# Rotation tables of a state-space scan: who builds them, and in what order the powers of C come

**Profile.** How to read it: one execution, slowest core, us unless ns; L and a number is a source line. 1 busy time by engine, 2 the same in 40 slices (tenths; PEclk the granted TensorE clock), 3 DMA queues, 4 the chain that set the end, 5 groups by cost and what they waited for, 6 DMA issues and landing times.

```text
span 1528.7 us, 29929 instructions
## 1 busy us (share of the span) xinstructions
PE 1372.0 (90%) x11330; PEld 1318.8 (86%) x11330; DVE 802.5 (52%) x1349; ACT 463.1 (30%) x1016; POOL 832.1 (54%) x760
## 2 busy tenths in 40 slices
PE   3248679989999999999989896899999999999998
PEld 2236559989999999999889894599999999999998
DVE  7988882244555555122277566554555555312253
ACT  2135442123343333210124116723343333220021
POOL 4899304645656656546445434454665665655552
PEclk9658789989999999999989997999999999999999
DMA  5010014322233233232653340032323223323231
GB/s 129 4 27 16 13 32 100 92 74 70 82 87 91 82 93 100 85 91 84 105 130 85 75 131 1 2 96 72 92 82 91 87 82 94 101 84 96 75 97 62
DMA packets 233793, 118.14 MB, mean 77 GB/s; under 512 B 34203, under 2 KB 232686, under 8 KB 233658
## 3 DMA queue, kind: packets, MB, share of 16 engines
q1 hardware_dynamic: 223958, 107.31, 25.1%
q10 hardware_dynamic: 9764, 9.84, 3.3%
HBM read 110.84 MB, written 6.09 MB: 76 GB/s over the span
## 4 chain that ended last, share of the span: by engine, by line
PE 76%; DVE 4%; ACT 2%; issue 2%; POOL 1%; ACTq 1%; DMA 0%; DVEq 0%; POOLq 0%
PE ACC L772 53%; PE MI L772 10%; PE SS L772 8%; PE MI L631 2%; POOL PB L604 1%; DVE RSTD L1707 1%; DVE WK L1959 1%; ACTq L1451 1%; PE SS L740 1%; PE SS L941 0%; DVE PB L2019 0%; DVE NL L1570 0%; PE SS L745 0%; PE SS L1059 0%; ACT PTR L1117 0%
## 5 line engine op out<-in xcount | busy, mean ns | idle before, releaser
L772 PE MATMUL ACC<-NH,SPL 128*128 128x272 f32 x2688 | 462.1, 291 | 5.6 <-DVE NL L1570 4.9
L578 POOL TENSOR_TENSOR SPL<-RAW,SPL 128x1024 fp32r<-128x1024 f32 (+2 forms) x172 | 451.2, 2623 | 14.3
L772 PEld LDWEIGHTS ACC<-NH,SPL 128*128 128x128 f32 x2688 | 385.9, 190 | 7.6 <-issue 6.6
L575 POOL TENSOR_TENSOR TIC<-EPSB 128x1 f32<-128x1 f32 x172 | 35.1, 204 | 581.0 <-PE ACC L772 415.0
L772 PE MATMUL ACC<-NL,SPL 128*128 128x272 f32 x1344 | 279.3, 289 | 0.0
L772 PE MATMUL ACC<-AH,SPL 128*128 128x272 f32 x1408 | 237.6, 289 | 0.0
L772 PEld LDWEIGHTS ACC<-NL,SPL 128*128 128x128 f32 x1344 | 213.4, 191 | 0.0
L772 PEld LDWEIGHTS ACC<-AH,SPL 128*128 128x128 f32 x1408 | 198.9, 188 | 0.2
L576 POOL TENSOR_SCALAR SPL<-RAW 128x1024 fp32r<-128x1024 f32 (+2 forms) x172 | 194.1, 1129 | 0.0
L772 PE MATMUL ACC<-AL,SPL 128*128 128x272 f32 x704 | 145.3, 287 | 0.0
L1570 DVE SCALAR_TENSOR_TENSOR ACC<-WK,CP,ACC 128x560 f32<-128x560 f32 x88 | 70.9, 805 | 96.4 <-ACT ACC L1117 90.0
(11 more groups left out here) (312 smaller groups left out, 2049.3 us busy)
## 6 DMA issues: line engine op xcount, KB each, us to landing
RAW<-in_w_up_dram SPq DMA_DIRECT2D x88, 512.0 KB
RAW<-in_w_down_dram SPq DMA_DIRECT2D x32, 704.0 KB
RAW<-in_w_glu_dram SPq DMA_DIRECT2D x16, 512.0 KB
RAW<-in_w_ple_gate_dram SPq DMA_DIRECT2D x16, 512.0 KB
RAW<-in_w_q_dram SPq DMA_DIRECT2D x16, 256.0 KB
RAW<-in_w_o_dram SPq DMA_DIRECT2D x32, 128.0 KB
UZ<-U SPq DMA_DIRECT2D x128, 17.0 KB, 1.8
XS<-in_x_prompt_dram SPq DMA_DIRECT2D x4, 512.0 KB, 4.9
```

Of the source, the lines that this page charges most:

```text
L575: PIN.tensor_tensor(TIC[:], EPSB[:], EPSB[:], ALU.add)
L578: PIN.tensor_tensor(lo, RAW[:, u, 0:kt, :], hi.bitcast(F32), ALU.subtract).then_inc(sem("split_done"), 1)
L772: last = mm(out[:, h, :], SPL[:, u, w, w0 + k, :], x[:, k0 + k, HT * h:HT * h + HT], start=start and k == 0 and n == 0, stop=stop and k == ...
```

**Starting point.**

| what | before |
|---|---|
| time, median of 3 | 1528.34 us |
| the profiled execution's own time | 1530.46 us |
| its span | 1528.7 us |
| TensorE matmul busy | 1372.0 us (90%) |
| VectorE busy | 802.5 us (52%) |
| GpSimd busy | 832.1 us (54%) |
| first turn of the scan begins | 90.59 us |
| GpSimd: first power of C begins | 22.22 us |
| GpSimd: quarters of the table end | 73.5, 112.2, 133.6, 156.5 us |
| GpSimd: first two weight strips split | 156.6 to 165.8 us |

**Computes.**

```python
dt = jnp.exp(log_dt)[:, None]
mag, ang = jnp.exp(lr * dt), li * dt
ab_re, ab_im = mag * jnp.cos(ang), mag * jnp.sin(ang)      # one complex factor a per state
...
bu_re = jnp.einsum('nlgc,gpc->nlgp', ug, bb_re)            # 64 groups of 16 channels, 64 states each
...
_, _, h_re, h_im = lax.associative_scan(_complex_affine_combine, (a_re, a_im, bu_re, bu_im), axis=1)
y = (jnp.einsum('nlgp,gcp->nlgc', h_re, c_re) - jnp.einsum('nlgp,gcp->nlgc', h_im, c_im))
```

**Modification.** The tables move from GpSimd to VectorE, in front of all eight turns and behind `U`; the operations and their sizes are the same. GpSimd makes powers 1 to 4 of C one after the other, clears its tiles, and goes on to the weight strips. The semaphore `turns_in` and the copy that raised it are gone.

```diff
--- before.py
+++ after.py
@@ -528,24 +528,7 @@
                     chain.link(PIN.tensor_tensor(tab[1], CAC[:, i, 1], wide(A_IM - o), ALU.mult))
                     chain.link(PIN.tensor_tensor(CAC[:, i + 1, o], tab[0], tab[1], (ALU.subtract, ALU.add)[o]))
 
-            def turns(g):
-
-                pairs = slice(8 * g, 8 * g + 8)
-                for lv in range(7):
-                    m = 2 ** lv
-                    for r in range(2):
-                        by = PR[:, TURNS + 3 * lv + r:TURNS + 3 * lv + r + 2, pairs].unsqueeze(3).to_broadcast([P, 2, 8, m])
-                        last = PIN.tensor_tensor(TB[:, r, :, :, 0:m],
-                                                 EROT[:, r, pairs, 0:m].unsqueeze(1).to_broadcast([P, 2, 8, m]), by, ALU.mult)
-                    chain.link(last)
-                    PIN.tensor_tensor(EROT[:, 0, pairs, m:2 * m], TB[:, 0, 0, :, 0:m], TB[:, 1, 0, :, 0:m], ALU.subtract)
-                    last = PIN.tensor_tensor(EROT[:, 1, pairs, m:2 * m], TB[:, 0, 1, :, 0:m], TB[:, 1, 1, :, 0:m], ALU.add)
-                    if lv < 6:
-                        chain.link(last)
-                last.then_inc(sem("turns_ready"), 1)
-                pool.wait_ge(sem("turns_ready"), g + 1)
-
-            for i in range(2):
+            for i in range(4):
                 more_c(i, (TAB[:, 0, :], TAB[:, 1, :]))
             PIN.memset(TAB[:, 0, 0:1], 0.0).then_inc(sem("tab_free"), 1)
 
@@ -553,16 +536,8 @@
             for t in (PBD, CBD, C0BD):
                 PIN.memset(t[:], 0.0)
             PIN.memset(KM[:], 0.0).then_inc(sem("zeros_set"), 1)
-            pool.wait_ge(sem("turns_in"), 1)
-            PIN.memset(EROT[:, 0, :, 0:1], 1.0)
-            chain.link(PIN.memset(EROT[:, 1, :, 0:1], 0.0))
-            turns(0)
-            tb = TB[:].rearrange("p a o q c -> p (a o) (q c)")
-            for i in range(2, 4):
-                more_c(i, (tb[:, 0, :], tb[:, 1, :]))
             PIN.memset(TIC[:], 0.0).then_inc(sem("ca_ready"), 1)
-            for g in range(1, PAIRS // 8):
-                turns(g)
+            pool.wait_ge(sem("ca_ready"), 1)
 
             def split(name, i, u, kt, count):
                 n = i * 2 + strip_of(name, u)
@@ -1673,7 +1648,6 @@
                 T(pr(t), pr(X4), pr(X5), S_)
                 T(pr(t + 2), pr(X4), pr(X5), S_)
                 link(T(pr(t + 1), pr(X6), pr(X6), A_))
-            cp(pr(X0), pr(X4)).then_inc(sem("turns_in"), 1)
 
 
             dve.wait_ge(sem("b_in"), 32)
@@ -1713,6 +1687,28 @@
                     VEC[:, V_GMIX + m:V_GMIX + m + 1], RSTD[:].rearrange("p (c i) -> p c i", i=STEPS),
                     M_, M_).then_inc(sem("u_ready"), 1)
 
+
+            def turns(g):
+
+                pairs = slice(8 * g, 8 * g + 8)
+                for lv in range(7):
+                    m = 2 ** lv
+                    for r in range(2):
+                        by = PR[:, TURNS + 3 * lv + r:TURNS + 3 * lv + r + 2, pairs].unsqueeze(3).to_broadcast([P, 2, 8, m])
+                        last = T(TB[:, r, :, :, 0:m],
+                                                 EROT[:, r, pairs, 0:m].unsqueeze(1).to_broadcast([P, 2, 8, m]), by, ALU.mult)
+                    link(last)
+                    T(EROT[:, 0, pairs, m:2 * m], TB[:, 0, 0, :, 0:m], TB[:, 1, 0, :, 0:m], ALU.subtract)
+                    last = T(EROT[:, 1, pairs, m:2 * m], TB[:, 0, 1, :, 0:m], TB[:, 1, 1, :, 0:m], ALU.add)
+                    if lv < 6:
+                        link(last)
+                last.then_inc(sem("turns_ready"), 1)
+                dve.wait_ge(sem("turns_ready"), g + 1)
+
+            nc.vector.memset(EROT[:, 0, :, 0:1], 1.0)
+            link(nc.vector.memset(EROT[:, 1, :, 0:1], 0.0))
+            for g in range(PAIRS // 8):
+                turns(g)
 
             dve.wait_ge(sem("h0_done"), 2)
             dve.wait_ge(sem("tab_free"), 1)
```

**Estimate beforehand.** One serial chain bounds this stretch: VectorE's set-up, eight turns, then the GLU. First turn 90.6 + 40 + 10 - 8 - 3 + 5, about 134 us; net 43 - 22, about 20 us later: 1547 us, 1538 to 1556.

**Effect.** Slower: a run takes 1.6% more time than it did.

The changed kernel took 1551.37 us (median of four, 1551.0 to 1551.55) against 1526.90 us for the kernel before (median of four, 1524.92 to 1529.1): 24.5 us more, ratio 1.0156 with a 95% interval of 1.0143 to 1.0168. The profiled execution took 1551.55 us, its span is 1549.8 us.

A forecast was written before the change was run, and what follows sets the result against it.

The forecast's parts named there:

- The price of the tables: VectorE's set-up: 28 operations with 6,096 columns per quarter, 10 us; four quarters 40 us, priced from chained 32- and 512-column operations.
- all of it lies on the path: Set-up before the first turn: all 40 us of tables come before `e_ready`, in one serial chain, making the first turn later.
- The tiles with B: VectorE's set-up: begin 10 us later beside GpSimd's four powers, then regain some 3 us, less about 5 for the weight strips.
- `U`: VectorE's set-up: eight operations took 13.95 us, 1.74 each; without GpSimd beside them about 0.75 each, so 8 us come back.
- Turns 0 to 5: Scan loop: 95.5 us before; undisturbed turns take 13.8, so about 73 us with a slow pipeline start, 22 us less.
- a slow start of the pipeline: Start of the scan loop: about 31 us to turn 2, counted within the 73 us for five turns.
- Behind the scan nothing was to change: From the GLU on, behind the scan: no change in time.
- The strongest way to the other side: Set-up and turns: contention cost nearly all they lost, tables only some 22 us; about 1523 us; within 0.3% chance 0.04.

**Why the prediction was right.**

The main cause of the 24.5 us: VectorE now spends 40.5 us on the tables of rotations, in a chain in which nothing else can go on, and what the move gives back elsewhere is less. Building the tables a second time made the kernel another 40.8 us slower (one execution, but its trace has the GLU later by the same 40.8). The tables on VectorE alone, with GpSimd's powers of C in two parts, already took 1550.6 us, 1.48% over the kernel before, where both halves of the change together take 1.56%. The powers in one go alone, with the tables left on GpSimd, cost 0.36%.

The prediction was 1547 us, 1538 to 1556, and slower: 43 to 44 us more up to the first turn (the first of the eight passes of the scan loop), 22 less in the turns. (Its own terms add up to 134.6 us for the first turn and to 22 us net, where it says 134 and 20.) Measured were 1551.4 us, 24.5 more; in the traces, 47.1 more up to the first turn and 26.2 less up to turn 5. Mechanism and sign of every term were right. That the sum came out within a few microseconds is in part luck: the set-up was 3 us dearer than the sum had it and the turns gave back 4 more, and the two misses cancel. Point by point:

- The price of the tables was read from other operations: 0.18 us for a chained operation of 32 columns and 0.69 for 512 give about 1.05 ns per column and 0.15 us fixed, so 40 us for 112 operations with 24,384 columns. Measured: 40.5 us. The Trainium skill (VectorE: DVE Perf Modes, § The TRN2 errata) gives (N + 151)/0.96 ns for an addition of two float32 tensors, 0.69 us for 512; the trace has 0.69 as well, for multiplications and subtractions.
- That all of it lies on the path was right too: `e_ready`, the semaphore behind which ScalarE and TensorE make the first inputs of the scan, is raised behind the tables, and in the whole stretch from 90.0 to 130.4 us TensorE, ScalarE and GpSimd are busy 0.00 us.
- The tiles with B (24 chained VectorE operations of 512 columns) were said to begin 10 us later, because GpSimd makes four powers without a break beside VectorE's short operations. With the powers in one go alone it was 9.8 us, 54.97 for 45.16 (a 32-column operation beside the powers took up to 1.32 us in the kernel before and not 1.10, which changes nothing in the sum). In the changed kernel it was 13.9: the split of the first two weight strips, expected beside the tiles with B, also met the last short operations in front of them, and four operations took 1.03, 2.33, 1.03 and 2.79 us for 0.18, 0.18, 0.18 and 0.69. The splits cost 6 us in all, where the prediction set 5: put off until VectorE is idle anyway, they let `U` begin 6.2 us earlier, and the kernel took 1544.6 us.
- `U` (eight VectorE operations of 544 columns) and the tiles with B were to get 8 and 3 us back from an undisturbed VectorE. `U` got 6.0 (7.91 us for 13.95): the estimate of 0.75 us for one of the eight was low, they take 0.99. The tiles with B got back 3.4, of which the split took 2.1 from the first. These terms, and the short operations above, put the first turn at 137.7 us instead of 134.
- Turns 0 to 5 were to take 73 us instead of 95.5. They took 69.4, 26.2 less: from turn 2 on 13.8 us each, as forecast, but turn 2 came 27.8 us behind turn 0 and not the 31 that the prediction took for a slow start of the pipeline, without a row for it. VectorE's same instructions were busy 56.9 us instead of 83.7; the difference is what GpSimd's tables and splits had cost it there. The same eight scan operations, for one, in turns 3 and 4 of the kernel before, beside GpSimd's last quarter of the table and after its work had ended:

```profile
148.49 9.72 DVE L1752 TENSOR_TENSOR_SCAN WK<-PR,V 128x128 f32<-128x128 f32 x8
...
172.10 2.63 DVE L1752 TENSOR_TENSOR_SCAN WK<-PR,V 128x128 f32<-128x128 f32 x8
```

- From turn 2 on the changed kernel's loop runs at 13.8 us a turn, with some 2.1 us in each in which VectorE waits for ScalarE's `VSM`, as it did in the last turns before.
- Behind the scan nothing was to change, and the traces show no change: 1296.9 us from the first product of the GLU before, 1296.0 after.
- The strongest way to the other side, that the tables take VectorE only 22 us because its pairs overlap and that nearly all its lost time was contention, did not happen. Pairs overlap only by a tenth of a microsecond (operations of 8 columns start 0.10 us apart, the next dependent one 0.21 behind), and with many columns hardly at all: two operations of 1,024 took 2.36 us, where their columns alone make 2.15 at 1.05 ns.

So up to turn 5 the change buys back about 33 us of interference (26.2 in the turns, 6.0 in `U`, 1.3 net in the tiles with B) and pays 40.5 for the tables and 13.9 for what GpSimd now does beside the short operations. The interference is an exclusion, in which one engine's instruction waits for the other's: with the powers in two parts, beside VectorE's operations of 512 columns, the two engines alternated one for one, VectorE's 0.69 us became 1.43 to 1.63 and GpSimd's 1.06 became 1.43 to 1.50. The Trainium skill (SBUF — State Buffer, § SBUF: two separate sides) states it: a VectorE operation with two inputs in SBUF and a GpSimd operation that reads SBUF share a pair of ports, and the second "fully blocks". The traces agree that they alternate, but the wait is shorter than the neighbour's recorded time: 1.43 us is less than 0.69 and 1.06 together, 1.75, and all in all VectorE lost about seven tenths of the time that GpSimd's operations take when hardly held up (9.8 us for 14.3, and 15.4 for 21.4).

Would another place have saved the change? Only in part. With three quarters of the tables put between the turns, the first turn came 30.3 us earlier but the last only 14.6, and the kernel took 1538.4 us, still 0.77% over the kernel before. VectorE then hardly waits between turns: it has no room for the work. What was not tried is a mixture, some quarters on each engine, nor the better places together.

**What to carry to other kernels.**

Work that a second engine does beside a busy one is worth moving only if the interference it causes is larger than its time on the busy engine, plus what its old owner will do in its place. Read the interference from the same instruction at two places (the same eight scan operations took 9.72 and 2.63 us in one trace here), price the moved work from chained operations of the same width on the engine that takes it, and then ask whether the place it goes to is a chain on which the others wait. GpSimd's freed time is not free either: what it starts earlier falls on whoever is busy then, and the same splits cost 6 us at 54 us and nothing at 125, when VectorE was idle.

**What the runs showed of the hardware that was not expected.**

- GpSimd's clearing of tiles does not hold VectorE. While four of them ran from 50.9 to 53.8 us in the changed kernel, VectorE's operations of 32 columns took 0.18 to 0.19 us, as with GpSimd idle; beside GpSimd's operations that read SBUF the same took up to 2.33. The Trainium skill (SBUF — State Buffer, § Who interferes with whom) says that a GpSimd instruction which only writes does not contend with a VectorE operation of two inputs; the trace agrees. Timeline of the changed kernel:

```profile
50.88 0.96 POOL L537 MEMSET PBD<- 128x1024 f32 x1
...
51.08 0.18 DVE L1650 TENSOR_TENSOR PR<-PR 128x32 f32<-128x32 f32 x1
...
55.33 2.41 POOL L553 TENSOR_TENSOR SPL<-RAW,SPL 128x1024 fp32r<-128x1024 f32 x1
55.45 2.33 DVE L1647 TENSOR_TENSOR PR<-PR 128x32 f32<-128x32 f32 x1
```

- Seven microseconds taken out of the set-up were worth four. With `e_ready` raised ahead of the tables, the first turn came 7.4 us earlier and the kernel took 1547.2 us. TensorE then made the first inputs at 94 to 98 us, stood idle until 133, was busy 5.8 of 8.5 us, and began the outputs of turn 0 at a granted clock of 0.51; in the changed kernel it stood idle until 131.9, was busy 10.8 of the 17.0 us up to 148.9, and ran the same outputs at 1.00. Those outputs took 8.4 us against 5.5. No run changed TensorE's work alone, so that its earlier pause lowered the clock is a reading of these two traces and not an experiment.
